# Expert rows added into the residual in device memory, and a last stage that reads one row per token

**Profile.** How to read it: one execution, slowest core, us unless ns; L and a number is a source line. 1 busy time by engine, 2 the same in 40 slices (tenths; PEclk the granted TensorE clock), 3 DMA queues, 4 the chain that set the end, 5 groups by cost and what they waited for, 6 DMA issues and landing times. The chain is left out here.

```text
span 3495.6 us, 48959 instructions
## 1 busy us (share of the span) xinstructions
PE 3183.7 (91%) x17509; PEld 2564.6 (73%) x17510; DVE 1239.6 (35%) x1745; ACT 967.5 (28%) x1330; POOL 1034.1 (30%) x797
## 2 busy tenths in 40 slices
PE   8999999999999998988999947989989899898980
PEld 8999999999999975667888835546557565464740
DVE  3322222100111135883112253325244444343457
ACT  4000000000000024771101124445445545354452
POOL 3444444444444310224445523111111111111110
PEclk9999999999999999999999978999999999999995
DMA  4112111212222284215435537889797989979798
GB/s 154 56 56 69 56 56 56 69 65 68 89 83 65 85 302 156 70 43 196 148 118 168 163 131 260 335 332 381 274 392 278 396 308 353 392 280 394 288 373 361
DMA packets 312561, 691.91 MB, mean 198 GB/s; under 512 B 26599, under 2 KB 155191, under 8 KB 269746
## 3 DMA queue, kind: packets, MB, share of 16 engines
q1 hardware_dynamic: 258740, 585.75, 46.0%
q10 hardware_dynamic: 37163, 66.14, 5.0%
q0 software_dynamic: 16576, 38.90, 3.2%
HBM read 666.70 MB, written 87.43 MB: 216 GB/s over the span
## 5 line engine op out<-in xcount | busy, mean ns | idle before, releaser
L295 PE MATMUL p_z<-hT_hi,p_w_hi 128*128 128x384 f32 x2256 | 756.9, 335 | 2.4 <-DVE p_xs L432 2.4
L297 PE MATMUL p_z<-hT_hi,p_w_lo 128*128 128x384 f32 x2256 | 755.3, 335 | 0.0
L296 PE MATMUL p_z<-hT_lo,p_w_hi 128*128 128x384 f32 x2256 | 755.2, 335 | 0.0
L2191 DVE TENSOR_TENSOR e_w_lo<-expert_raw,e_w_hi 128x2048 fp32r<-128x2048 f32 x160 | 365.4, 2292 | 198.8 <-ACT e_w_hi L2059 197.8
L295 PEld LDWEIGHTS p_z<-hT_hi,p_w_hi 128*128 128x128 f32 x2256 | 424.2, 188 | 2.7 <-DVE p_xs L432 2.7
L296 PEld LDWEIGHTS p_z<-hT_lo,p_w_hi 128*128 128x128 f32 x2256 | 424.3, 188 | 0.0
L297 PEld LDWEIGHTS p_z<-hT_hi,p_w_lo 128*128 128x128 f32 x2256 | 424.2, 188 | 0.0
L277 POOL TENSOR_TENSOR p_w_raw<-p_w_raw,gain 128x1024 f32<-128x1024 f32 x96 | 182.1, 1897 | 671.7 <-issue 332.6
L2059 ACT ACTIVATE e_w_hi<-expert_raw 128x2048 fp32r<-128x2048 f32 x160 | 306.4, 1916 | 241.7 <-PE e_gu L1901 128.6
L1725 POOL COPY e_gather_idx<-e_table 128x2 int32 (+1 forms) x33 | 14.2, 431 | 825.0 <-PE e_t L1832 626.4
L283 POOL TENSOR_TENSOR p_w_lo<-p_w_raw,p_w_hi 128x1024 fp32r<-128x1024 f32 x96 | 237.6, 2475 | 7.7
(11 more groups left out here) (383 smaller groups left out, 4833.7 us busy)
## 6 DMA issues: line engine op xcount, KB each, us to landing
expert_raw<-w_ei SPq DMA_DIRECT2D x256, 1024.0 KB, 9.5
expert_raw<-w_eo SPq DMA_DIRECT2D x128, 1024.0 KB, 11.5
p_w_raw<-w_in SPq DMA_DIRECT2D x96, 512.0 KB, 3.9
m_w_raw<-w_out SPq DMA_DIRECT2D x64, 512.0 KB, 4.3
d_k<-cache_k SPq DMA_DIRECT2D x8, 2048.0 KB, 14.9
d_v<-cache_v SPq DMA_DIRECT2D x8, 2048.0 KB, 10.3
rows_back<-expert_rows SPq DMA_DIRECT2D x12, 1024.0 KB, 15.9
n_x<-x SPq DMA_DIRECT2D x9, 1024.0 KB, 5.2
```

The source lines that it names most:

```text
L295: pe.matmul(out, w_hi[:, k, :], x_hi[:, xk, cols], start=(k == 0), stop=False)
L296: pe.matmul(out, w_hi[:, k, :], x_lo[:, xk, cols], start=False, stop=False)
L297: mm = pe.matmul(out, w_lo[:, k, :], x_hi[:, xk, cols], start=False, stop=(k == KT - 1))
L2191: dve.tensor_tensor(w_lo[:, s, :], raw[:, r, :], w_hi[:, s, :], ALU.subtract).then_inc(lo_done[r], 1)
```

**Timings so far.**

- time, median of 3: 3503.25 us (3502.14 to 3503.64)
- profiled execution: 3497.33 us, span 3495.6 us
- busy PE / DVE / ACT / POOL: 3183.7 / 1239.6 / 967.5 / 1034.1 us
- moved by DMA: 691.91 MB, mean 198 GB/s
- software queue (gathers, scatters): 38.90 MB, 3.2% of 16 engines' span

**Reference program.**

```python
hp = hp + mixer(...)                       # called x1 in the kernel: residual rows after the mixer
lg = hf @ w_rg + b_rg; g = argmax(lg)      # expert group of a token
top_v, top_i = lax.top_k(le_g, TOP_K)      # two experts inside it
w_tok = gate_g * softmax(top_v)
gate, up = split(ragged_dot(xs, w_ei, sizes), 2)
ys = ragged_dot(silu(gate) * up, w_eo, sizes)
y = zeros_like(hf).at[tok_s].add(ys * w_s[:, None])
hp = hp + y
y_prompt = rms_norm(hp, norm_final)        # all in fp32
```

**Change tried.** The scatters add their rows into `x1`, the residual in device memory, instead of writing them to `expert_rows`. Both expert rows of a token go to the same place; scatters of different groups wait for each other as before. The last stage loads one row per token, squares it in one pass and scales it in one pass. Its nine loads are issued by the expert stage's SyncE program once all scatters have landed, and the final gain is loaded before that. The residual tiles are no longer loaded ahead.

```diff
-                pool.iota(rows[:, k * NT:(k + 1) * NT, 1], pattern=[[P, NT]], base=k * TOK, channel_multiplier=1)
+                pool.iota(rows[:, k * NT:(k + 1) * NT, 1], pattern=[[P, NT]], base=0, channel_multiplier=1)
...
-                pool.indirect_dma_start(out=io.expert_rows, out_offset=bass.IndirectOffsetOnAxis(
+                pool.indirect_dma_start(out=io.x1, out_offset=bass.IndirectOffsetOnAxis(
                     ap=row_idx[:, r:r + 1].bitcast(U32), axis=0), in_=y[:, r, :], in_offset=None,
-                    bounds_check=TOPK * TOK - 1, oob_is_err=False).then_inc(y_stored, 16)
+                    bounds_check=TOK - 1, oob_is_err=False, compute_op=ALU.add).then_inc(y_stored, 16)
...
# SyncE, behind the last group
-                sp.dma_start(x_back[:], io.x1[RAW * P:(RAW + 1) * P, :]).then_inc(x1_loaded, 16)
+                sp.dma_start(g_final[:], io.norm_final.to_broadcast([P, D])).then_inc(g_loaded, 16)
+                all_pairs = pairs(sp, MAXG)
                 for u in range(RAW):
                     sp.wait_ge(lo_done[u], 2 * count + 1)
-                    sp.dma_start(raw[:, u, :], io.x1[u * P:(u + 1) * P, :]).then_inc(raw_loaded[u], 16)
-                all_pairs = pairs(sp, MAXG)
+                    c.hold(sp)
+                    if u < AHEAD:
+                        sp.sem_inc(raw_loaded[u], 16)
+                for u in range(AHEAD):
+                    sp.wait_ge(lo_done[u], 2 * count + 2)
                 sp.wait_ge(y_stored, 16 * (count + all_pairs))
                 c.hold(sp)
-                for u in range(AHEAD):
-                    sp.wait_ge(lo_done[u], 2 * count + 2)
-                    for n in range(TOPK):
-                        rows = slice(n * TOK + u * P, n * TOK + (u + 1) * P)
-                        sp.dma_start(rows_back[:, n, u, :], io.expert_rows[rows, :]).then_inc(rows_loaded[u], 16)
...
+                for t in range(NT):
+                    sp.dma_start(final_tiles[t], io.x1[t * P:(t + 1) * P, :]).then_inc(sums_loaded[t], 16)
...
# last stage, VectorE (the two additions of each half are gone)
+                dve.wait_ge(g_loaded, 16)
+                for t in range(NT):
                     dve.wait_ge(root_done, t + 1)
+                    dve.reciprocal(rstd[:, t:t + 1], total[:, t:t + 1]).then_inc(rstd_done, 1)
                     dve.wait_ge(rstd_done, t + 1)
+                    dve.scalar_tensor_tensor(tiles[t], tiles[t], rstd[:, t:t + 1], g[:], ALU.mult, ALU.mult).then_inc(ready, 1)
# last stage, ScalarE
+                def square(t):
+                    act.wait_ge(sums_loaded[t], 16)
+                    if t > 0:
+                        act.wait_ge(squared, t)
+                    act.activation(junk[:], tiles[t], ACT.Square, accum_out=total[:, t:t + 1]).then_inc(squared, 1)
```

More of the change, by code:

```diff
@@ L1542, in load_unit, with phase_experts @@
     eng.dma_start(raw[:, r, :].rearrange("p (a n) -> p a n", a=w.shape[1]), w).then_inc(raw_loaded[r], 16)
-def phase_experts(c, raw, raw_loaded, x_back, w_hi, w_lo, rows_back, rows_loaded):
+def phase_experts(c, raw, raw_loaded, w_hi, w_lo, whole_units, g_final, g_loaded, final_tiles, sums_loaded):
     nc, io, sem = c.nc, c.io, c.sem
@@ L1620, in phase_experts @@
         HC = DE // 2
-        y_free, x1_loaded = sem("e_y_free"), sem("e_x1_loaded")
+        y_free = sem("e_y_free")
         def group_count(eng):
@@ L1746, in _ @@
                     pool.iota(rows[:, k * NT:(k + 1) * NT, 0], pattern=[[P, NT]], base=0, channel_multiplier=1).then_inc(consts, 1)
-                    pool.iota(rows[:, k * NT:(k + 1) * NT, 1], pattern=[[P, NT]], base=k * TOK, channel_multiplier=1).then_inc(consts, 1)
+                    pool.iota(rows[:, k * NT:(k + 1) * NT, 1], pattern=[[P, NT]], base=0, channel_multiplier=1).then_inc(consts, 1)
                 pool.affine_select(out=tri[:], in_=tri[:], compare_op=ALU.is_gt, fill=0.0, base=0, pattern=[[1, P]],
@@ L1755, in _ @@
                     for h in range(2):
-                        pool.iota(rows[:, k * NT:(k + 1) * NT, 4 + h], pattern=[[2 * P, NT]], base=2 * k * TOK + h, channel_multiplier=2).then_inc(consts, 1)
+                        pool.iota(rows[:, k * NT:(k + 1) * NT, 4 + h], pattern=[[2 * P, NT]], base=h, channel_multiplier=2).then_inc(consts, 1)
                 pool.wait_ge(consts, 17)
@@ L1781, in _ @@
                 pool.dma_start(table[:, 6:, :], slot_tiles[:, 6:, 0:4]).then_inc(table_loaded, 16)
-                halves_of_rows = io.expert_rows.rearrange("r (h n) -> (r h) n", h=2)
+                halves_of_rows = io.x1.rearrange("r (h n) -> (r h) n", h=2)
                 def body(g):
@@ L1802, in scatter @@
                                 ap=twice_idx[:, 0:1].bitcast(U32), axis=0), in_=y[:, 0, 0:D // 2], in_offset=None,
-                                bounds_check=2 * TOPK * TOK - 1, oob_is_err=False).then_inc(y_stored, 16)
+                                bounds_check=2 * TOK - 1, oob_is_err=False, compute_op=ALU.add).then_inc(y_stored, 16)
                             return
                         for r in range(tiles_of(kind)):
-                            pool.indirect_dma_start(out=io.expert_rows, out_offset=bass.IndirectOffsetOnAxis(
+                            pool.indirect_dma_start(out=io.x1, out_offset=bass.IndirectOffsetOnAxis(
                                 ap=row_idx[:, r:r + 1].bitcast(U32), axis=0), in_=y[:, r, :], in_offset=None,
-                                bounds_check=TOPK * TOK - 1, oob_is_err=False).then_inc(y_stored, 16)
+                                bounds_check=TOK - 1, oob_is_err=False, compute_op=ALU.add).then_inc(y_stored, 16)
                     by_kind(pool, g, scatter)
@@ L1988, in up_small @@
                                 pe.wait_ge(lo_done[u % RAW], 2 * g + u // RAW + 2)
-                                unit = rows_back[:, 0, u % SPL, :]
+                                unit = whole_units[:, u % SPL, :]
                             else:
@@ L2064, in copy_whole @@
                     act.wait_ge(used[s], 3 * g + u // SPL + 1)
-                    act.activation(rows_back[:, 0, s, :], raw[:, r, :], ACT.Copy).then_inc(lo_done[r], 1)
+                    act.activation(whole_units[:, s, :], raw[:, r, :], ACT.Copy).then_inc(lo_done[r], 1)
                 def keep_rows_hi(tile, r, quads):
@@ L2408, in _, with phase_final @@
                 used_groups(dve, group_count(dve), body)
-def phase_final(c, early, first_rows, first_loaded):
+def phase_final(c, tiles, sums_loaded, g, g_loaded):
     nc, io, sem = c.nc, c.io, c.sem
-    DEEP = 3
-    HD = D // 2
-    NE, NF = len(early), len(first_rows)
     with ExitStack() as mem:
[L2418 to L2439, removed]
-        with nc.Block() as block:
[L2443 to L2454, removed]
@@ L2456, in _ @@
+        total, rstd = (mem.enter_context(nc.sbuf_tensor(f"f_{n}", [P, NT], F32)) for n in ("total", "rstd"))
+        junk = mem.enter_context(nc.psum_tensor("f_junk", [P, D], F32))
+        squared, root_done, rstd_done, ready, stored = (sem(f"f_{n}") for n in ("squared", "root_done", "rstd_done", "ready", "stored"))
+        with nc.Block() as block:
             @block.vector
             def _(dve):
[L2458 to L2470, removed]
@@ L2472, in scale @@
-                def scale(t):
+                dve.wait_ge(g_loaded, 16)
+                for t in range(NT):
                     dve.wait_ge(root_done, t + 1)
-                    dve.reciprocal(rstd[:, t:t + 1], parts[:, t, 0:1]).then_inc(rstd_done, 1)
+                    dve.reciprocal(rstd[:, t:t + 1], total[:, t:t + 1]).then_inc(rstd_done, 1)
                     dve.wait_ge(rstd_done, t + 1)
-                    for h in range(2):
-                        dve.scalar_tensor_tensor(half(x_tile(t), h), half(x_tile(t), h), rstd[:, t:t + 1], half(g[:], h), ALU.mult,
-                                                 ALU.mult).then_inc(ready, 1)
@@ L2495, in square @@
                 def square(t):
[L2496 to L2500, removed]
+                    act.wait_ge(sums_loaded[t], 16)
+                    if t > 0:
+                        act.wait_ge(squared, t)
+                    act.activation(junk[:], tiles[t], ACT.Square, accum_out=total[:, t:t + 1]).then_inc(squared, 1)
                 square(0)
                 for t in range(NT):
-                    act.wait_ge(mean_ready, t + 1)
-                    act.activation(parts[:, t, 0:1], parts[:, t, 0:1], ACT.Sqrt, bias=c.eps[:], scale=1.0 / D).then_inc(root_done, 1)
+                    act.wait_ge(squared, t + 1)
+                    act.activation(total[:, t:t + 1], total[:, t:t + 1], ACT.Sqrt, bias=c.eps[:], scale=1.0 / D).then_inc(root_done, 1)
                     if t + 1 < NT:
                         square(t + 1)
-                    act.wait_ge(ready, 2 * t + 2)
-                    act.dma_start(io.y_all[t * P:(t + 1) * P, :], x_tile(t)).then_inc(stored, 16)
+                    act.wait_ge(ready, t + 1)
```

(15 more changed lines are left out.)

**Predicted.** The prediction took transfers instead of VectorE to bound the tail, and the expert stage's rings to absorb most of the added reads. Its sum was 3503 - 30 (tail) + 10 (added reads) = 3483 us, range 3466 to 3503.

**After the run.** New time over old: 1.0019, so close to no change.

The kernel with the change takes 3508.62 us (median of 20, 3502.05 to 3515.18), the kernel before, timed again beside it, 3501.73 us (median of 20): ratio 1.0019, 95% interval 1.0012 to 1.0025. It is about 7 us slower where 20 us faster was forecast, and outside the range of 3466 to 3503 us.

What follows compares the result with a forecast made beforehand.

Steps and rivals of the forecast that it cites:

- the term of 30 us: Behind the last scatter: without the additions the end comes at 3466 us instead of 3495.6, 30 us less.
- after its issue and not 10: Start of the tail: the last adding scatter was taken to land 10 us after its issue; the median before was 8.5.
- 51 were forecast: In the tail: nine loads and nine stores of 1 MB, 18.9 MB at 370 GB/s, take 51 us.
- the transfers alone would then set the end: Behind the last scatter: transfers of 51 us set the pace, as arithmetic needs only 3.4 us a tile, 31 for nine.
- a fifth: Expert stage: of 49 us ring time for the added reads, a fifth, 10 us, lengthens the path; gaps take the rest.
- the second step: Expert stage: a longer landing of scatters hides, as the next group needs its output tile only some 20 us later.
- The way to the other side: Expert stage: 38 adding scatters delay weights 1 us each, 38 us against the tail's 30, giving 3511 us; slower had chance 0.13.

**Why the prediction was wrong.**

**What held.** The forecast was that a tail paced by VectorE's additions would lose about 30 us. From the last scatter to the end it fell from 92.7 to 53.6 us in the traces, and with scatters that write and do not add the kernel takes 3460.84 us, 41 us less than before; the term of 30 us was put some 10 us too low. The last scatter's rows were loaded again 5.6 us after its issue and not 10, and from there the 18.9 MB of loads and stores took 48 us where 51 were forecast. That the transfers alone would then set the end held only in part: the DMA share is 0.88, but the chain of waits runs through ScalarE's root and VectorE's scaling, 3.30 us a tile.

**What failed: a fifth.** The forecast gave the added reads 49 us of ring time, from 18.9 MB at 341 GB/s and a DMA share of 0.89, and let a fifth of it, 10 us, reach the path, since TensorE was busy 92% and the rings had gaps. No row gave that fifth. The main cause of the outcome is that the ring time of the adding scatters' reads reaches the path as a whole, since it delays the weight stream: with the adding alone taken out the kernel fell from 3508.62 to 3460.84 us, 47.8 us, not 10. So the two terms of the forecast, -30 and +10 us, measured -41.2 and +47.8. The ring time itself was sized fairly: in the expert stage the share of the gathers' and scatters' queue rose from 8.2% of 1253 us to 11.0% of 1308 us, 103 to 144 us, 41 more. The loss is even above that. The wait of the second step below is part of the rest, and so may be the clock: in the 13 intervals named next TensorE's mean granted clock fell from 0.96 to 0.90 and its busy time grew by 12.9 us. How the rest divides between the two is not shown.

**Why not a fifth.** The gaps of the rings and the scatters do not lie at the same place. The share of 0.89 is a mean over stretches of different kinds. From a small group's scatter to that of a large group behind it, the DMA share was 0.80 before the change; from a large group's scatter to that of a small group behind it, it was 0.97. The reads of a large group's scatter, the one with the most rows, fall into that last kind. Of the 53.3 us that the expert stage grew in the traces, 46.3 lie in its 13 intervals; in one of them weight loads land in 11.2 us instead of 7.5. The traced run with the change is one of the slowest of its kernel, so 53.3 is above what the medians give; with the copy of the scatter's indices moved to a later place, in a trace at the fast end, the stage grew by 42.6 us, 41.2 of them in the same intervals.

**That it is the bytes.** Adds of half the columns, as many rows and DMAs and with the same 1.60 us of GpSimd to issue each, took 3456.69 us, as little as plain scatters of whole rows. Plain scatters with 18.9 MB of plain reads beside them took 1291.1 us from first to last scatter, where adding scatters with the same order of work took 1290.0 us. Plain ones without reads, in the order of work of the change, took 1247.0. The Trainium skill, "DMA: Bandwidth & Descriptors", section "Rules for kernel authors", states: "The accumulate reads its destination and writes it later". The trace agrees in the ring time, which for half adds is that of whole writes (8.1% and 8.2% of the stage).

**A second step that failed.** The forecast held that a longer landing hides, since the next group needs its output tile only some 20 us later. The landing of a large group's scatter grew from 9.5 to 13.1 us, and the tile is not all that waits for it: in a small group VectorE copies the next scatter's indices first, ahead of the product that TensorE needs. TensorE's wait for that product grew from 14.0 to 35.6 us. With the copy moved behind the product it fell back to 13.7, but the time only from 3508.62 to 3504.14 us, as TensorE's waits for the copies of the weights that ScalarE and VectorE make, 32.1 us before that move, grew to 50.9 and filled most of what came free. It is a small part of the cause, and by medians of separate series its size is uncertain by a few us.

The way to the other side that the forecast named, scatters holding up the weights by 1 us each, was the right mechanism, with a chance of 0.13: 47.8 us over 38 scatters is 1.3 us each. That its 3511 us comes within 3 us of the measured time is partly luck, since it set 38 us against 30 where 47.8 stood against 41.2.

**What to carry to other kernels.**

In this kernel an adding scatter took the ring time of twice its bytes (adds of half rows as much as writes of whole ones). Before trading loads at the end for adds in the middle, look at which stretch the adds fall in and whether a transfer sets the pace there, not at the mean DMA share of the stage. Here 41 us won in the tail were paid back, and more, mostly behind the scatters of the large groups, where the rings had been busy 0.97 of the time. Where a DMA gets longer, look for every wait on its semaphore, also those of engines that only prepare the next one.

**What was not expected of the hardware.**

The profile's count of bytes leaves out what an adding DMA reads: the queue shows 38.90 MB before and after, while its share of the engines' span rose from 3.2% to 4.4%. Rings at 90% or more at a counted 208 to 230 GB/s were the sign. GpSimd takes 1.60 us to issue an adding scatter of a tile where a plain one takes 1.03 us.
